# Attention scores in pairs of steps over four PSUM banks, projections over two

## The diff under test

The score tile becomes two tiles of two banks each, used in turn, and the `MM` rotation shrinks from four banks to two. `work_order` now emits two score items in a row, then their norm items, then twice a value item with half of the pair's fills behind it. A score waits for the exp of the step before the last, where it waited for that of the last.

```diff
-NMM = 4
+NMM = 2
...
-        for si, s in enumerate(st):
-            order.append(("qk",) + s)
-            lagging.append(s)
-            order += norms.get(si, [])
-            goal = total * (si + 1) / len(st)
-            half = (done + goal) / 2
-            while fills and done + weight(fills[0]) / 2 < half:
-                done += weight(fills[0])
-                order.append(fills.pop(0))
-            if len(lagging) > LAG:
-                value_step()
+        for si in range(0, len(st), 2):
+            pair = st[si:si + 2]
+            order += [("qk",) + s for s in pair]
+            lagging += pair
+            for sj in range(si, si + len(pair)):
+                order += norms.get(sj, [])
+            goal = total * (si + len(pair)) / len(st)
+            for part in (1, 2):
+                if len(lagging) > 2:
+                    value_step()
+                upto = done + (goal - done) / (3 - part)
+                while fills and done + weight(fills[0]) / 2 < upto:
+                    done += weight(fills[0])
+                    order.append(fills.pop(0))
             for w in later:
-                w[0] -= 1
+                w[0] -= len(pair)
             while later and later[0][0] <= 0:
                 order.append(later.pop(0)[1])
-            while fills and done + weight(fills[0]) / 2 < goal:
-                done += weight(fills[0])
-                order.append(fills.pop(0))
...
-    S = ps("S", [128, 1024])
+    S = [ps("S0", [128, 1024]), ps("S1", [128, 1024])]
...
-            if n >= 1:
-                e.wait_ge(s_exp, n)
-            sc = S
+            if n >= 2:
+                e.wait_ge(s_exp, n - 1)
+            sc = S[n % 2]
...
-                e.activation(out=PT[:, n % NPT, :], in_=S[:, :], func=AF.Exp).then_inc(s_exp, 1)
+                e.activation(out=PT[:, n % NPT, :], in_=S[n % 2][:, :], func=AF.Exp).then_inc(s_exp, 1)
```

## What the kernel has to compute

```python
def encoder_layer(x, c, w_ada, b_ada, g_pre, g_post, w_in, na_rpb, sw_sink, w_pa, w_pb, w_out):
    ...
    h = rms_norm(x, g_pre) * (1 + scale) + shift
    proj = jnp.einsum('bsd,de->bse', h, w_in)
    qa, ka, va, za, qb, kb, vb, zb, ga, gb = jnp.split(proj, cuts, axis=-1)
    oa = neighbourhood_attention(...)          # softmax(q k + bias) v over an 8 x 16 window
    oa = oa.reshape(B, S, NA_WIDTH) * jax.nn.silu(za)
    ob = sliding_window_attention(...)         # |t - s| <= 128, ALiBi and a sink
    ob = ob.reshape(B, S, SW_WIDTH) * jax.nn.silu(zb)
    merged = (jax.nn.sigmoid(ga) * jnp.einsum('bse,ed->bsd', oa, w_pa)
              + jax.nn.sigmoid(gb) * jnp.einsum('bse,ed->bsd', ob, w_pb))
    y = jnp.einsum('bsd,de->bse', merged, w_out)
    return x + gate * rms_norm(y, g_post)
```

## Where the time went without the edit

| | |
|---|---|
| time, median of 3 runs | 2757.95 us |
| profiled execution | 2755.62 us, span 2754.1 us (cores 2730.4 to 2754.1) |
| busy, share of the span | PE 95%, PEld 46%, DVE 52%, ACT 51%, POOL 25% |
| chain that ended last | PE 82%, DMA 9%, issue 3%, DVE 2% |
| exp, L665 | x650, 664.2 us busy |
| tanh, L648 | x480, 286.2 us busy |
| granted TensorE clock, mean | 0.984 |

### One profiled run, no edit

The page is one execution under the profiler, slowest core; times in us unless marked ns, Lnnn a source line. Parts: engine busy times, 40 slices in busy tenths (PEclk is TensorE's granted clock), DMA queues, the critical chain, the costliest instruction groups (busy, mean ns, idle before and its releaser), DMA issues.

```text
span 2754.1 us, 60365 instructions; the slowest of 8 cores (2730.4 to 2754.1 us)
## 1 busy us (share of the span) xinstructions
PE 2617.9 (95%) x20400; PEld 1277.6 (46%) x20400; DVE 1438.3 (52%) x2499; ACT 1408.8 (51%) x2094; POOL 676.0 (25%) x992
## 2 busy tenths in 40 slices
PE   6789799999999999999999999999999899999977
PEld 3444344444444454445444444444444444444433
DVE  1355355565645555555555565555555555556553
ACT  3455355554555545455555545554555455555532
POOL 1012222231322222222223232222222222313222
PEclk9999899999999999999999999999999999999989
DMA  9665954554555454445454544555454545444444
GB/s 276 166 181 142 217 190 158 188 167 157 182 163 196 154 187 158 159 158 185 165 180 170 175 167 161 182 161 190 154 180 156 164 161 181 159 172 152 156 138 134
DMA packets 91349, 470.79 MB, mean 171 GB/s; under 512 B 10776, under 2 KB 10904, under 8 KB 68016
## 3 DMA queue, kind: packets, MB, share of 16 engines
q1 hardware_dynamic: 53472, 323.79, 35.0%
q0 software_dynamic: 25488, 99.10, 12.9%
q10 hardware_dynamic: 12096, 44.05, 4.9%
HBM read 424.92 MB, written 57.18 MB: 175 GB/s over the span
## 4 chain that ended last, share of the span: by engine, by line
PE 82%; DMA 9%; issue 3%; DVE 2%; POOL 1%; ACT 1%; SPq 0%; DVEq 0%; POOLq 0%; ACTq 0%
PE MM L443 34%; PE MM L435 21%; PE MM L568 10%; DMA y<-xr 5%; PE OB L518 5%; PE S L493 4%; DMA wbuf<-wu 2%; PE S L498 2%; PE MM L452 2%; PE MM L473 1%; PE MM L554 1%; DVE xr L826 1%; PE MM L464 1%; DMA hT<-w_ada 1%; ACT PT L665 1%
## 5 line engine op out<-in xcount | busy, mean ns | idle before, releaser
L443 PE MATMUL MM<-hT,wbuf 128*128 128x512 bf16 (+1 forms) x4720 | 1117.0, 381 | 19.1 <-DMA wbuf<-wu 14.3
L665 ACT ACTIVATE PT<-S 128x1024 bf16<-128x1024 f32 x650 | 664.2, 1022 | 291.1 <-PE S L498 148.8
L443 PEld LDWEIGHTS MM<-hT,wbuf 128*128 128x128 bf16 x4720 | 424.5, 98 | 490.4 <-issue 55.0
L648 ACT ACTIVATE th<-MM 128x512 f32<-128x512 f32 x480 | 286.2, 596 | 503.4 <-PE MM L443 372.9
L706 DVE TENSOR_TENSOR PT<-PT,TN 128x1024 bf16<-128x1024 bf16 x350 | 280.1, 801 | 397.0 <-ACT PT L665 394.7
L435 PE MATMUL MM<-wbuf,hT 128*128 128x512 bf16 x1952 | 462.8, 381 | 5.6 <-DMA wbuf<-wu 4.1
L933 POOL TENSOR_TENSOR mT<-m 128x512 bf16<-128x512 f32 x160 | 213.2, 1332 | 567.1 <-DVE m L807 566.0
L929 POOL TENSOR_TENSOR oab<-otmp,sz 128x256 bf16<-128x256 f32 x320 | 220.0, 708 | 442.1 <-DVE otmp L733 441.6
L706 DVE TENSOR_TENSOR PT<-PT,TS 128x1024 bf16<-128x1024 bf16 x230 | 183.7, 799 | 255.8 <-ACT PT L665 255.5
L568 PE MATMUL MM<-oT,wbuf 128*128 128x512 bf16 x1280 | 315.3, 380 | 0.0
L435 PE MATMUL MM<-wbuf,mT 128*128 128x512 bf16 x1280 | 306.0, 383 | 9.8 <-POOL mT L933 5.8
(11 more groups left out here) (81 smaller groups left out, 1941.7 us busy)
## 6 DMA issues: line engine op xcount, KB each, us to landing
wbuf<-win_bf SPq DMA_DIRECT2D x152, 1024.0 KB, 5.5
wbuf<-win_bf SPq DMA_DIRECT2D x152, 768.0 KB, 5.0
xs<-xe ACTq DMA_DIRECT2D x84, 512.0 KB, 4.7
xr<-xe POOLq DMA_DIRECT2D x80, 512.0 KB, 5.4
y<-xr POOLq DMA_DIRECT2D x80, 512.0 KB, 6.1
wbuf<-win_bf SPq DMA_DIRECT2D x19, 512.0 KB, 6.9
wbuf<-wu POOLq DMA_DIRECT2D x8, 1024.0 KB, 13.6
win_bf<-wbuf SPq DMA_DIRECT2D x8, 1024.0 KB, 10.1
```

The lines of the kernel that those rows point to most:

```text
L443: m = e.matmul(bank[:, 0:ntok], lhsT=ws[:, kc, c0:c0 + 128], rhs=src[:, kc, 0:ntok], start=(kc == 0), stop=(kc == 7))
L648: e.activation(out=th[:, i % 2, :], in_=bank[:, :], func=AF.Tanh, scale=0.5).then_inc(s_th, 1)
L665: e.activation(out=PT[:, n % NPT, :], in_=S[:, :], func=AF.Exp).then_inc(s_exp, 1)
```

## Expected

TensorE was taken to bound the kernel where the change acts. Block terms of 16 us, cut for overlap to 13.5, times 20 blocks gave 270 us; less 50 us, +220 us: 2980 us, range 2850 to 3130.

## On the chip

New time over old: 1.1095, so slower.

The changed kernel takes 3059.26 us (median of 4 runs, 3056.77 to 3059.6) against 2757.38 us (median of 4): 1.1095 times as long, 95% interval 1.1073 to 1.1116, or about 302 us more.

What follows compares the result with a forecast made beforehand.

Steps and rivals of the forecast that it cites:

- waits for the two missing banks: On TensorE, projections wait for their bank to be emptied: 13.5 us per token block, 20 blocks, 270 us.
- denser order: On TensorE, pairing hides half of a score's 0.33 us hold-off of the next projection, once per pair: about 50 us saved.
- second pair of score banks: At the score matmuls: they never wait for an exp, so the wait these banks would remove isn't there.
- G and P: Projections emptied by a tanh of 0.60 us plus hand-overs (G) or 0.68 us on DVE (P): 4 us per block.
- Y with its transposes: Projection emptied by both ACT and DVE, whose eviction also waits for the residual: Y put at 4 us per block.
- Z: Projection read by both ACT and DVE, about 1.6 to 1.9 us, level with what hides it while engines are idle.
- two normalisations in one pair: On ACT, both halves of a normalisation fall into one pair, with GpSimd's answer between: 5 us per block for two.
- turns and late value steps: Waits on TensorE at turns and at value steps that come late: 3 us per block.

## Review

### Why the prediction was right, and where its sum was off

The forecast was 2980 us, 2850 to 3130, slower with a chance of 0.88; measured were 3059 us. The direction and the mechanism were right, the sum was 80 us short (+220 forecast, +302 measured): it had 270 us of waits for the two missing banks less 50 us that a denser order of matmuls would give back. In the trace TensorE stands 266 us longer than before, close to the 270, but it is also busy 37.5 us longer (2655.4 against 2617.9) where 50 less were forecast.

**The main cause.** Two banks for the projections are too few: a projection waits until ACT or DVE has emptied the bank of the item before the last. Shown by runs: with the old order and two banks in place of four the kernel took 2929 us, +170; with the paired order and four banks (made room for by letting values and half of the scores share banks, all instructions kept) 2759 us, so that the two banks given back took back all of the 302 us; with three 2797 us; with the same sharing and two banks 3062 us, so the sharing itself costs nothing. The paired order adds its 130 us only where banks are short and evictions come late: it puts two exps, two weighings and at times both halves of a normalisation ahead of them in the in-order streams of ACT and DVE. With the halves of those normalisations one pair apart the kernel took 2998 us, 62 less; with the second score of a pair moved to the pair's middle 3027 us, 32 less (66 and 37 by the ratios to the kernel before). The second of these edits also gives up the pairing on TensorE, so its 32 us do not price the two exps alone. The rest of the 130 us stays open.

**Nothing to win from the second pair of score banks.** That scores did not wait for the exp before the change was read rightly: over the whole span of the kernel before, TensorE's score matmuls waited 3.1 us for the exp (2.0 + 1.1).

**The gain of 50 us from a denser order did not reach the time.** This is the larger error of the sum. With four banks the paired order took 2759.04 us against 2759.45 us. TensorE's work did become denser by what was forecast, 50.5 us less busy time, but value steps waited 45.4 us longer for DVE to finish the group before. I had put late value steps among the costs of the missing banks; with four banks they are the price of the pairing itself, and cancel its gain. That DVE's second weighing delays them is argued from the order, not tested.

In the changed kernel the value steps wait only 3.1 us longer than before, so there the gain went another way: with the same instructions in the same order TensorE was busy 2655.4 us with two banks and 2567.4 us with four, 88 us apart. Two causes can be put in numbers, both as estimates. The mean granted clock is 0.971 against 0.982; what is missing to full speed is worth at most 39 us more (0.029 x 3058 us less 0.018 x 2746 us). And TensorE stops 327 times in place of 104: a projection's record of 1.90 us normally has its last 0.17 us under the next item, which starts after 1.73 us, and a stop loses that, 223 x 0.17 = about 38 us. The forecast had neither. The rest of the 88 us is open.

**The terms by block** (20 blocks; measured are the waits in the changed kernel's trace or, for the normalisations, the run with their halves apart):

| term | forecast us | measured us |
|---|---|---|
| G and P | 4 | 4.7 (55.7 + 38.7 over the span) |
| Y with its transposes | 4 | 4.1 (57.5 + 24.3) |
| Z | none: "level with what hides them" | 4.0 (41.4 + 37.9), part of it held by normalisations |
| two normalisations in one pair | 5 | 3.1 (62 us back) |
| turns and late value steps | 3 | value waits 37.4 us against 34.3 before, 0.2; turns have no row of their own |

The other error is the Z: I counted its eviction as level with what hides it and gave it no time, and it cost about 4 us a block. G, P and Y came out near, the normalisations and the turns with late value steps were put too high. That the waits together came out at 266 us against 270 is thus luck in part: a term left out and terms put too high cancel. A Z needs a tanh and then a DVE operation, about 1.3 us of work, with hand-overs level with one projection; that leaves no slack for two exps ahead of it. The rows share their time: a Z's wait is often a normalisation's wait, which is why the column isn't a sum.

How one such wait comes about, in the changed kernel (timeline, start us, length us):

```profile
1319.85 1.93 ACT L665 ACTIVATE PT<-S 128x1024 bf16<-128x1024 f32 x2
...
1321.66 1.07 ACT L606 ACTIVATE xn<-xs 128x1024 bf16<-128x1024 f32 x1
1321.67 1.03 PE L568 MATMUL MM<-oT,wbuf 128*128 128x512 bf16 x4
...
1323.32 0.55 POOL L908 TENSOR_TENSOR small<-small 128x1 f32<-128x1 f32 x1
...
1323.96 1.15 ACT L612 ACTIVATE xn<-xs,small 128x1024 bf16<-128x1024 f32 x1 [1.14 <-POOL small L908]
1325.01 0.58 ACT L648 ACTIVATE th<-MM 128x512 f32<-128x512 f32 x1
...
1325.74 1.60 PE L568 MATMUL MM<-oT,wbuf 128*128 128x512 bf16 x4 [3.04 <-ACT th L648]
...
1327.59 4.54 PE L443 MATMUL MM<-hT,wbuf 128*128 128x512 bf16 x16
```

Two exps, then the first half of a normalisation (L606), then 1.14 us of waiting for GpSimd's small operations (L908 is the last), then the second half (L612): ACT starts the tanh at 1325.01 though the G was there before 1322. TensorE stands for 3.04 us. With four banks and the same order of items no row of this kind is left above 5 us. The Trainium skill, page "Perfetto Trace Analysis", section "Optimization Strategy", says that the same gap repeating on the engine that should be full can mean that SBUF or PSUM has no room for the next tile; the traces here agree, with 66 waits for `t` of at most 1.7 us in the changed kernel and none with four banks.

### What to carry to other kernels

Before taking banks from one rotation for another, look for the wait that the receiving side is to lose; if the profile has no such row, only the loss is left. Price the loss by the eviction chain: count the engines that read a bank in turn, add what stands ahead of them in their in-order streams, and compare with the shortest item that runs on the other banks; here three banks nearly covered it (+1.4%) and two did not (+6% in the old order, +11% in pairs). When items are regrouped, check which dependent halves now stand side by side in one engine's stream: moving one half of two normalisations per block a pair of steps later gave back 62 us.

### What the runs showed of the hardware

A wait costs more than its length. After the 3.04 us wait in the timeline above, four matmuls of a P took 1.60 us instead of 1.03, and 16 matmuls of two projections 4.54 us instead of 3.62. The granted clock in those stretches (busy us and count of PE, PEld, DVE, ACT, POOL, then PEclk, DMA share, GB/s):

```profile
1328.00:1329.00 1.00, 1.00 (x4) 0.45 (x3) 0.13 (x1) 0.00 (x0) 0.72 (x1) 0.50 0.47 104
1327.70:1332.20 4.50, 4.50 (x24) 1.76 (x23) 0.43 (x1) 0.60 (x1) 1.26 (x1) 0.81 0.51 178
1332.20:1340.00 7.80, 5.17 (x52) 2.59 (x48) 3.77 (x5) 3.01 (x4) 1.26 (x1) 1.00 0.51 165
```

0.50 from 1328 to 1329 us, that is 1.2 GHz, 0.81 over the whole stretch from 1327.7 to 1332.2 us, and 1.00 after it. Over the span the granted clock is 0.971 on the profiled core, against 0.984 before; what is missing to full speed is worth at most 45 us more than before (an estimate: 0.029 x 3058 us less 0.016 x 2754 us), and less where the engine stood still anyway. The Trainium skill, page "TensorE: Matmul & The Clock Gate", section "A second HAM failure mode: psum-queue depth-cycling", describes an engine that idles between groups of matmuls as it cycles through PSUM banks and loses clock by it, while the median matmul keeps 379 ns. The stretch above agrees in that the clock fell after a wait for a bank, but after one wait of 3.04 us; the run with the old order and two banks does not: TensorE waits there for evictions too (141.6 us in the rows for `t`, `m` and `sz`, none longer than 1.6 us), at 0.986 to 0.990 over all cores. Stops cost there without the clock: on the cores with a full record of matmuls TensorE is busy 2642 to 2654 us, against 2618 to 2625 us in the kernel before.
